# Input projection of an attention block: two transpose banks, three staging buffers, five accumulators, and weight pieces loaded one per unit

### What does this kernel compute?

```python
h = rms_norm(x, mix_norm_g[i])
u = h @ w_in[i]                                   # 1024 -> 4096
dq, dk, dv, bq, bk, bv, z = jnp.split(u, IN_SPLIT_IDX, axis=-1)
dq = rms_norm(dq.reshape(B, S, DIFF_HEADS, 2, HEAD_DIM), diff_q_norm_g[i])   # dk, bq, bk likewise, by head of 64
...
a = diff_attention(dq, dk, dv, lam, diff_slopes)
b = dilated_attention(bq, bk, bv, dil_slopes).reshape(B, S, DIL_WIDTH)
y = jnp.concatenate([a, b], axis=-1) * jax.nn.silu(z)
x = x + y @ w_out[i]
...                                               # gate, second block
```

### What was edited?

The transposed heads go to two PSUM banks in turn instead of one, and the accumulators are five instead of six. There are three staging buffers for the transposed parts; the third lies on the memory of the two v staging buffers, so its first use waits for the stores of the first v group, and the second v group's first copy waits for the third buffer's stores. Weight piece 3 is asked for ahead of tile 3, and pieces 4, 5 and 6 are asked for in units 1, 2 and 3 instead of all in unit 1.

```diff
-    STEPS, CHUNKS, RAWS, ACCS, STAGES, XS = 4, 5, 2, 6, 2, 3
+    STEPS, CHUNKS, RAWS, ACCS, STAGES, TURNED, XS = 4, 5, 2, 5, 2, 3, 3
...
+        v_stage_at = at - STAGES * BANK * 4
+        last_parts = nc.alloc_sbuf_tensor_at("last_parts", [P, 2, BANK], F32R, offset=v_stage_at)
...
-        n_turn = ph.banks("n_turn", 1)[:, 0]
+        n_turn = ph.banks("n_turn", 2)
...
+        def part_of(j, which):
+
+            return n_parts[:, which, j % TURNED] if j % TURNED < STAGES else last_parts[:, which]
+
+        def stored_jobs(s):
+            return 32 * len(range(s, len(JOBS), TURNED))
...
             load_w(1)
             load_x(2)
             load_w(2)
+            load_w(3)
             load_x(3)
-            load_w(3)
             load_x(4)
             for u in range(len(UNITS)):
                 for t in tiles_after(u):
                     if t + 1 < NT:
                         load_x(t + 1)
-                if u == 1:
-                    for n in range(4, 7):
-                        load_w(n)
+                if 1 <= u <= 3:
+                    load_w(3 + u)
...
@@ make_n_hi(j), ScalarE
-                if j >= STAGES:
-                    act.wait_ge(n_stored[j % STAGES], 32 * (j // STAGES))
+                if j >= TURNED:
+                    act.wait_ge(n_stored[j % TURNED], 32 * (j // TURNED))
+                elif j >= STAGES:
+                    for s in range(STAGES):
+                        act.wait_ge(v_stored[s], 16 * len(range(s, NT, STAGES)))
...
@@ keep_values(u, i), ScalarE
+                if m == NT:
+                    act.wait_ge(n_stored[STAGES], stored_jobs(STAGES))
...
@@ turn_heads(j), TensorE
-                if j >= 1:
-                    pe.wait_ge(n_lo_made, pieces_until[j])
+                if j >= 2:
+                    pe.wait_ge(n_lo_made, pieces_until[j - 1])
...
-                        mm = pe.transpose(n_turn[:, at:at + P], rows[:, m % 2, col:col + P], c.ident[:, :])
+                        mm = pe.transpose(n_turn[:, j % 2, at:at + P], rows[:, m % 2, col:col + P], c.ident[:, :])
```

More of the change, by code:

```diff
@@ L276, in first_projection @@
         n_parts = ph.sb("n_parts", [P, 2, STAGES, BANK], F32R)
-        n_hi, n_lo = n_parts[:, 0], n_parts[:, 1]
         at = nc.sbuf_base - 2 * STAGES * BANK * 4
         gained_x = [nc.alloc_sbuf_tensor_at(f"gained_x{i}", [P, KT, P], F32, offset=at + i * D * 4) for i in range(2)]
+        v_stage_at = at - STAGES * BANK * 4
+        last_parts = nc.alloc_sbuf_tensor_at("last_parts", [P, 2, BANK], F32R, offset=v_stage_at)
         stat = ph.sb("stat", [P, NT])
@@ L320, in first_projection @@
         n_lo_made = ph.sem("n_lo_made")
-        n_stored = ph.sems("n_stored", STAGES)
+        n_stored = ph.sems("n_stored", TURNED)
         v_staged = ph.sem("v_staged")
@@ L390, in store_parts @@
                 sp.wait_ge(n_lo_made, pieces_until[j + 1])
-                for which, part in enumerate((n_hi, n_lo)):
+                for which in range(2):
                     out = (k_parts if kind == "k" else q_parts)[blk:blk + blocks, which].rearrange("b s e t -> (s e) b t")
-                    src = part[:, j % STAGES].bitcast(F32).rearrange("p (b t) -> p b t", b=blocks)
-                    sp.dma_start(out[:, :, t * P:(t + len(norms)) * P], src).then_inc(n_stored[j % STAGES], 16)
+                    src = part_of(j, which).bitcast(F32).rearrange("p (b t) -> p b t", b=blocks)
+                    sp.dma_start(out[:, :, t * P:(t + len(norms)) * P], src).then_inc(n_stored[j % TURNED], 16)
             def load_for_attention(done):
                 if done == 2:
-                    for s in range(STAGES):
-                        sp.wait_ge(n_stored[s], 32 * len(range(s, len(JOBS), STAGES)))
+                    for s in range(TURNED):
+                        sp.wait_ge(n_stored[s], stored_jobs(s))
                     ready.load_q(sp, 0)
@@ L514, in make_n_hi @@
                     act.wait_ge(tab_made, DIFF_BLOCKS + DIL_HEADS + 2)
-                if j >= STAGES:
-                    act.wait_ge(n_stored[j % STAGES], 32 * (j // STAGES))
+                if j >= TURNED:
[3 more added lines that the diff above has]
+                        act.wait_ge(v_stored[s], 16 * len(range(s, NT, STAGES)))
                 for at, blk in pieces_of(j):
-                    act.activation(n_hi[:, j % STAGES, at], n_turn[:, at], ACT.Copy, scale=gain_of(j, blk)).then_inc(n_hi_made, 1)
+                    act.activation(part_of(j, 0)[:, at], n_turn[:, j % 2, at], ACT.Copy, scale=gain_of(j, blk)).then_inc(n_hi_made, 1)
             def keep_values(u, i):
@@ L638, in make_n_lo @@
                 for at, blk in pieces_of(j):
-                    dve.scalar_tensor_tensor(out=n_lo[:, j % STAGES, at], in0=n_turn[:, at],
-                                             scalar=gain_of(j, blk), in1=n_hi[:, j % STAGES, at].bitcast(F32),
+                    dve.scalar_tensor_tensor(out=part_of(j, 1)[:, at], in0=n_turn[:, j % 2, at],
+                                             scalar=gain_of(j, blk), in1=part_of(j, 0)[:, at].bitcast(F32),
                                              op0=ALU.mult, op1=ALU.subtract).then_inc(n_lo_made, 1)
```

### What does the profiler show before the change?

How to read it: one execution, slowest core, us unless ns; L and a number is a source line. 1 busy time by engine, 2 the same in 40 slices (tenths; PEclk the granted TensorE clock), 3 DMA queues, 4 the chain that set the end, 5 groups by cost and what they waited for, 6 DMA issues and landing times. The chain is left out here.

```text
span 943.4 us, 14232 instructions; the slowest of 8 cores (933.0 to 943.4 us)
## 1 busy us (share of the span) xinstructions
PE 872.5 (92%) x5480; PEld 738.1 (78%) x5480; DVE 457.2 (48%) x974; ACT 422.6 (45%) x745; POOL 213.0 (23%) x177
## 2 busy tenths in 40 slices
PE   3889999999799998999979999999888998989986
PEld 2667888888688876888847888877667988989986
DVE  5637424442444423000069998788635545445642
ACT  3435332234322333111455877677762345356641
POOL 0021230014100142002511332312313413146210
PEclk9998999999999999999999999999988999999988
DMA  5454142226422265475332426541225344335201
GB/s 159 130 172 143 66 130 88 90 88 203 132 75 90 90 199 157 151 274 168 110 153 107 151 83 249 191 162 46 85 75 174 114 124 145 90 112 179 91 23 45
DMA packets 69955, 120.62 MB, mean 128 GB/s; under 512 B 5968, under 2 KB 49536, under 8 KB 67456
## 3 DMA queue, kind: packets, MB, share of 16 engines
q1 hardware_dynamic: 69888, 119.71, 39.3%
HBM read 90.31 MB, written 29.38 MB: 127 GB/s over the span
## 5 line engine op out<-in xcount | busy, mean ns | idle before, releaser
L169 PE MATMUL p_acc<-p_w_hi,h_hi 128*128 128x512 f32 x608 | 245.0, 403 | 22.5 <-DVE p_w_lo L456 15.8
L171 PE MATMUL p_acc<-p_w_hi,h_lo 128*128 128x512 f32 x608 | 240.3, 395 | 0.0
L170 PE MATMUL p_acc<-p_w_lo,h_hi 128*128 128x512 f32 x608 | 240.1, 395 | 0.0
L169 PEld LDWEIGHTS p_acc<-p_w_hi,h_hi 128*128 128x128 f32 x608 | 116.2, 191 | 47.0 <-DVE p_w_lo L456 16.2
L171 PEld LDWEIGHTS p_acc<-p_w_hi,h_lo 128*128 128x128 f32 x608 | 116.2, 191 | 24.9
L170 PEld LDWEIGHTS p_acc<-p_w_lo,h_hi 128*128 128x128 f32 x608 | 116.5, 192 | 22.9
L456 POOL TENSOR_TENSOR p_w_lo<-p_w_raw,p_w_hi 128x1024 fp32r<-128x1024 f32 x28 | 66.8, 2390 | 286.8 <-ACT p_w_hi L495 286.8
L639 DVE SCALAR_TENSOR_TENSOR p_n_parts<-p_n_turn,p_g_tab,p_n_parts 128x256 fp32r<-128x256 f32 (+1 forms) x88 | 34.8, 443 | 109.5 <-ACT p_n_parts L518 109.5
L995 ACT ACTIVATE d_w_t<-d_turn 128x384 f32<-128x384 f32 (+1 forms) x120 | 62.0, 540 | 54.4 <-PE d_turn L1153 54.3
L1245 POOL TENSOR_TENSOR w_lo<-w_raw,w_hi 128x1024 fp32r<-128x1024 f32 x24 | 59.6, 2487 | 100.2 <-ACT w_hi L1240 100.2
L1140 PE MATMUL d_score<-k,q 64*128 64x512 f32 (+2 forms) x504 | 70.7, 399 | 6.5 <-DVE d_neg_top L1086 5.3
(11 more groups left out here) (187 smaller groups left out, 1592.7 us busy)
## 6 DMA issues: line engine op xcount, KB each, us to landing
w_raw<-in_w_rest SPq DMA_DIRECT2D x46, 512.0 KB, 5.0
p_w_raw<-in_w_in SPq DMA_DIRECT2D x32, 512.0 KB, 5.0
k_parts<-p_n_parts SPq DMA_DIRECT2D x64, 256.0 KB, 2.5
k<-k_parts SPq DMA_DIRECT2D x16, 1024.0 KB, 8.1
k_z<-in_x_columns SPq DMA_DIRECT2D x16, 512.0 KB, 5.0
v_rows<-p_v_stage SPq DMA_DIRECT2D x32, 256.0 KB, 2.9
v<-v_rows SPq DMA_DIRECT2D x8, 1024.0 KB, 6.1
q_parts<-p_n_parts SPq DMA_DIRECT2D x12, 256.0 KB, 3.7
```

Of the source, the lines that this page charges most:

```text
L169: pe.matmul(out, left[0], right[0], start=first, stop=False)
L170: pe.matmul(out, left[0], right[1], start=False, stop=False)
L171: return pe.matmul(out, left[1], right[0], start=False, stop=last)
```

### How fast was the old version?

| what | value |
|---|---|
| time, median of 3 runs | 949.58 us (948.41 to 951.38) |
| the profiled execution: its own time / span of its slowest core | 945.27 us / 943.4 us |
| spans of cores 0 to 7 | 943.4, 933.0, 941.8, 936.1, 942.3, 935.6, 933.6, 941.4 us |
| mean granted TensorE clock | 0.976 to 0.982 of full speed |
| busy share on core 0: TensorE, VectorE, ScalarE, GpSimd | 92%, 48%, 45%, 23% |
| TensorE's idle time in the first 450 us of core 1, for: h_lo / the transpose bank's parts / the normalised rows | 3.2 / 4.5 / 1.1 us |
| one 512-wide eviction of an accumulator on ScalarE (L526, 32 of them) | 687 ns |

### What was expected?

TensorE was taken to bound the kernel through the projection, so only its idle spots and slowed clock could be won. Core 0 would win about 20 us, the slowest-core time about 14 us, giving 936 us, range 930 to 943.

### Did it help?

Run time went down by 1.0%.

| | before | changed |
|---|---|---|
| time, median of 20 runs each, taken together | 952.39 us | 942.44 us (937.62 to 948.77) |
| ratio | | 0.990 (95% interval 0.9878 to 0.9922) |
| profiled execution: its own time / span of its slowest core | 945.27 / 943.4 us | 944.86 / 943.0 us |
| mean of the eight cores' spans in that execution | 938.4 us | 932.2 us |
| start of the last projection matmul, mean of the eight cores | 472.2 us | 464.1 us |

The kernel became 1.0% faster, about 9.5 us. The two profiled executions happen to be alike in their slowest core (943.4 and 943.0 us) though the kernels are not; the mean over the cores, and where the projection ends on each core, show the change better.

A forecast was written before the change was run, and what follows sets the result against it.

The forecast's parts named there:

- Three weight loads hold the load queue; one per unit frees it: Projection, core 0: three weight loads issued together hold the queue 14.47 us, delaying h_lo; 7.9 us lost, 4.8 of it waiting.
- Weight piece 3, asked for ahead of tile 3, brings back some 2 us of the start: Start of core 0: of the 2.5 us start wait beyond 13.3 us, the earlier load wins back some 2 us.
- Two banks take away the transposes' wait for the bank, the third buffer mostly that for the rows: Core 0's two query groups: bank waits 5.9 us, row waits 3.0 us; gains 6 us in the first, about 4 other.
- Five accumulators instead of six should cost nothing: a unit of two tiles fills two banks, and a bank is wanted again a whole unit after it was full: Projection's accumulator banks: giving up one of six was claimed to cost nothing, with each bank reused a whole unit later.
- The rival named: Freed bank late at each of 36 units, some 0.7 us each, 25 us in all, giving 961 us; slower given 0.03.
- The sum: Core 0 wins about 20 us, core 1 8, one like core 7 perhaps 12; time follows the slowest, about 14 less.

### Why was the prediction right in direction and range, and what it missed?

**The main cause of what was measured.** The change won about 1%, 9.5 us, and most of that is the new order of the loads. Made alone, that order gave a time of 0.9935 of the kernel before and let the projection end at 465.9 us instead of 472.2 (mean of the eight cores); the whole change ends it at 464.1, so that 6.3 of its 8.1 us are the loads'. The rest of the change adds little, because the accumulator given up for the second transpose bank costs what that bank wins: TensorE waits 6.2 us a core (mean) in the last z unit for a bank that ScalarE has not emptied. With six accumulators and one transpose bank beside the new loads and the third staging buffer, the projection ends at 464.6 us and that wait is absent. With the changed kernel's five accumulators kept, but the gates of the first z unit moved ahead of two weight conversions, the wait is gone too, the projection ends at 458.8 us, and the time is 933.3 us, 0.981 of the kernel before; so the second bank and the third buffer together are worth some 7 us (465.9 to 458.8), some 1.3 of them the buffer's.

**"Three weight loads hold the load queue; one per unit frees it": right.** It was sized on core 0 by a stretch that ran 57 instead of 94 matmuls, 7.9 us with the slower clock behind the wait. After the change that stretch ran 92 at full clock. The load order alone cut the waits for h_lo (the low part of the activations) from a mean of 4.8 to 2.0 us, and those for the sums of squares from 1.8 to 0.3.

**"Weight piece 3, asked for ahead of tile 3, brings back some 2 us of the start": right.** On core 0 the second wait for a weight piece is gone (15.8 us in two waits before, 13.8 in one after). In the mean of the cores the waits for weight pieces and sums of squares together fell from 15.5 to 13.4 us.

**"Two banks take away the transposes' wait for the bank, the third buffer mostly that for the rows": the first right, the second only partly.** The bank waits went from a mean of 4.9 us a core to none. The rows' waits went from 2.5 to 1.4 us with the change, but with six accumulators and one bank beside the same third buffer they were 2.8 us, and 3.5 us with the gates moved; so the third buffer does not rule them, and what does was not tested.

**"Five accumulators instead of six should cost nothing: a unit of two tiles fills two banks, and a bank is wanted again a whole unit after it was full": wrong, and this is the step that failed.** It was argued from units of two tiles. The last two units have three each and follow one another: six banks in two units, so the third tile of the last one wants a bank of the unit just ended, 24 matmuls (some 5.4 us) after it was full, and not a whole unit. Even that need cost nothing: with the gates moved ahead the wait was 0.2 us on one core and absent on seven. But ScalarE works in program order, and ahead of the gate stood a weight conversion that waited 3.96 us for its load, the conversion (1.06 us) and a table load (1.28 us). Five accumulators alone, with nothing else changed, made the kernel 1.0% slower (ratio 1.0055 to 1.0146) with that wait on every core, 4.6 us in the mean.

The Trainium skill, PSUM — Partial Sum Buffer, section Engine vs sequencer instructions, says that the queue of ScalarE is strictly first in, first out; this trace agrees: the first gate's data were there before 443.2 us, and it ran at 449.68, right behind the conversion at 447.31 and the table load. The Trainium skill, ScalarE: Activation LUTs, section What ACT_TABLE_LOAD costs, gives 1283 ns for the load and 1380 ns of draining beside it; the load was 1.28 us here, but it began (448.38 us) as the conversion before it ended (447.31 + 1.06), and from its start to that of the gate passed only 1.30 us, so by the measurement the draining does not count in this place.

**The rival named.** The strongest way to a slower kernel was given as a late bank in each of 36 units, 0.7 us each (one eviction of a bank). The mechanism was the true one, the place and size were not: it happens in one unit of 36, and costs there not one eviction of 0.7 us but 5.1 to 7.2 us, since the eviction stands behind other work, and then slow matmuls.

**The sum.** For core 0 some 20 us were forecast. Its projection ended 11.4 us earlier (477.9 to 466.5), after it had lost 7.2 us in the new wait and about 12 x 0.20 = 2.4 us in the twelve matmuls behind it that ran at the lower clock; so 21 us were won elsewhere, as forecast, and 9.6 given back. On core 7 the projection ended 7.9 us earlier, and 6.9 us were lost in the wait and some 1.4 in seven slow matmuls; so some 16 us were won elsewhere, where 12 were forecast. The forecast of 936 us (14 us less) lay 6.4 us below the measured 942.44, and the range of 930 to 943 barely held it. That it did is partly luck, as two misses went opposite ways: without the missed wait the kernel took 933.3 us, some 18 us less than the kernel before, so the gains of the cores other than core 0 were set too low, and the cost set at nothing took some 9 us of them back (0.981 against 0.990). The step from the cores to the time was weak as well: it took the order of the cores in one execution, core 0 slowest and core 1 fastest, for a lasting one. In eleven other executions of the kernel before, each of the eight cores was the slowest at least once.

**What the later stages take back.** In the profiled executions, 8.1 us are won at the end of the projection and 6.2 us in the mean of the spans, as if the later stages took something back. But the profiled execution of the kernel before is shorter in that mean than each of those eleven. Over all of these the mean of the eight cores' spans is 942.4 us; over the 20 executions of the changed kernel it is 931.9 us, 10.5 us less, and over the four with the gates moved 925.6 us. So these show nothing taken back. What stays open is what sets the transposes' waits for the rows, and how the gain of the loads divides between weight piece 3 and pieces 4 to 6.

### What carries over to other kernels?

Before giving up a buffer of a rotating set, count how many are wanted by each pair of neighbouring units, the odd ones at the end included, and not only by the common one. Where the count is one short, the price is not the eviction's own duration but all that stands ahead of it in the evicting engine's program, so put the eviction ahead of work that waits for a load. And a queue that issues in program order should never be given a load whose buffer comes free late ahead of loads that could go.

### What did the runs show of the hardware that was not expected?

After a wait of 7.2 us core 0 ran twelve matmuls some 0.43 us apart (1.2 GHz of the two levels) before they were 0.23 us apart again; after 6.9 us core 7 ran seven. The ends of the two slow stretches, core 0 and then core 7:

```profile
455.28 0.63 PE L171 MATMUL p_acc<-p_w_hi,h_lo 128*128 128x512 f32 x1
455.70 0.47 PE L169 MATMUL p_acc<-p_w_hi,h_hi 128*128 128x512 f32 x1
```

```profile
450.26 0.80 PE L169 MATMUL p_acc<-p_w_hi,h_hi 128*128 128x512 f32 x1 [6.88 <-ACT k_z L545]
...
452.56 0.63 PE L171 MATMUL p_acc<-p_w_hi,h_lo 128*128 128x512 f32 x1
452.99 0.58 PE L169 MATMUL p_acc<-p_w_hi,h_hi 128*128 128x512 f32 x1
453.40 0.39 PE L170 MATMUL p_acc<-p_w_lo,h_hi 128*128 128x512 f32 x1
```

So waits of nearly equal length are followed by slow stretches of 5.3 us (450.42 to 455.70) and 3.1 us (450.26 to 453.40). Such draws may be one reason why eight cores with the same program differ, which was not tested: in 20 executions of the changed kernel the slowest core made the time anything from 937.62 to 948.77 us, while the mean of the eight cores' spans stayed within 929.7 to 934.5 us.
